# Seven of eight weight blocks tile by tile in the last column half of an encoder block's second feed-forward product

**Profile.** One profiled execution on the slowest core, in us unless ns is written; L12 is line 12 of the kernel. 1 busy time (PEld: TensorE's weight loads), 2 busy tenths in 40 slices (PEclk: granted clock), 3 DMA queues, 4 the chain that ended last, 5 costly groups with the idle time before them and its releaser, 6 DMA issues.

```text
span 1151.0 us, 15184 instructions; the slowest of 8 cores (1145.1 to 1151.0 us)
## 1 busy us (share of the span) xinstructions
PE 1122.4 (98%) x5390; PEld 518.7 (45%) x5498; DVE 515.5 (45%) x729; ACT 264.2 (23%) x426; POOL 129.8 (11%) x250
## 2 busy tenths in 40 slices
PE   6999999999999999999999999999999999999997
PEld 2544444444444444444443444444444444444444
DVE  0555465322248443512188446552222764342347
ACT  0324322211124333100011343221111343330000
POOL 4012200000011010100120121000000101000000
PEclk8999999999999999999999999999999999999999
DMA  9985686355555574774437439553434717544312
GB/s 135 182 134 122 133 139 114 63 83 83 92 84 100 97 125 78 110 123 73 74 84 178 101 91 178 94 101 47 72 66 75 127 37 123 82 81 81 64 47 110
DMA packets 47641, 114.54 MB, mean 100 GB/s; under 512 B 20560, under 2 KB 21072, under 8 KB 47056
## 3 DMA queue, kind: packets, MB, share of 16 engines
q0 software_dynamic: 24624, 88.36, 46.9%
q1 hardware_dynamic: 22944, 25.21, 8.0%
HBM read 189.33 MB, written 8.39 MB: 172 GB/s over the span
## 4 chain that ended last, share of the span: by engine, by line
PE 91%; DMA 6%; issue 1%; DVE 1%; POOL 0%; ACT 0%; DVEq 0%; POOLq 0%; ACTq 0%
PE ps L261 91%; DMA ring<-wblk 4%; DMA regR<-xT 1%; DVE regQ L829 0%; POOL ring L144 0%; DVE st L848 0%; DVE regQ L846 0%; DVE regP L505 0%; DVE t L488 0%; DVE t L490 0%; POOL regR L144 0%; DVE regQ L834 0%; ACT t L484 0%; DVE t L500 0%; DVEq L923 0%
## 5 line engine op out<-in xcount | busy, mean ns | idle before, releaser
L261 PE MATMUL ps<-regR,ring 128*128 128x512 bf16 x2879 | 656.9, 380 | 15.6 <-DMA regR<-xT 7.1
L261 PEld LDWEIGHTS ps<-regR,ring 128*128 128x128 bf16 x2944 | 285.9, 98 | 355.6 <-issue 22.8
L261 PE MATMUL ps<-ring,regP 128*128 128x512 bf16 (+1 forms) x1036 | 220.4, 373 | 1.1
L144 POOL DMA_DIRECT2D ring<-wblk x145 | 77.5, 540 | 760.3 <-PE ps L261 757.5
L261 PEld LDWEIGHTS ps<-ring,regP 128*128 128x128 bf16 x1056 | 103.3, 98 | 118.0
L261 PE MATMUL ps<-regP,ring 128*128 128x512 bf16 x628 | 147.3, 379 | 0.6
L796 DVE TENSOR_TENSOR regP<-t 128x512 bf16<-128x512 f32 x128 | 87.7, 691 | 117.1 <-ACT t L795 117.1
L795 ACT ACTIVATE t<-ps 128x512 f32<-128x512 f32 x128 | 75.9, 596 | 136.6 <-PE ps L261 125.0
L261 PEld LDWEIGHTS ps<-regP,ring 128*128 128x128 bf16 x640 | 62.6, 98 | 75.5
L846 DVE SCALAR_TENSOR_TENSOR regQ<-regQ,ps 128x512 f32<-128x512 f32 (+1 forms) x33 | 22.2, 671 | 132.3 <-PE ps L261 132.2
L499 ACT ACTIVATE t<-ps 128x512 f32<-128x512 f32 x48 | 28.2, 598 | 204.6 <-PE ps L261 195.9
(11 more groups left out here) (62 smaller groups left out, 551.9 us busy)
## 6 DMA issues: line engine op xcount, KB each, us to landing
ring<-wblk POOLq DMA_DIRECT2D x129, 512.0 KB, 7.5
bigW<-wbig POOLq DMA_DIRECT2D x4, 2048.0 KB, 22.1
regQ<-x SPq DMA_DIRECT2D x16, 512.0 KB, 4.9
y<-regQ SPq DMA_DIRECT2D x15, 512.0 KB, 3.4
ring<-wblk POOLq DMA_DIRECT2D x16, 384.0 KB, 10.0
regR<-xT POOLq DMA_DIRECT2D x8, 256.0 KB, 13.2
regR<-xT POOLq DMA_DIRECT2D x4, 512.0 KB, 14.0
t<-ln1g SPq DMA_DIRECT2D x2, 512.0 KB, 7.2
```

What stands on the lines that cost most here:

```text
L144: self.items.append(lambda e, out=out, in_=in_, sem=sem: e.dma_start(out=out, in_=in_, transpose=transpose).then_inc(sem, 16))
L261: return lambda e: e.matmul(out, lhsT=l, rhs=r, start=st, stop=sp_)
```

**Timings so far.**

- time, median of 3 runs (lowest to highest): 1152.09 us (1151.79 to 1156.9)
- the profiled execution's own time: 1152.53 us
- its span on the slowest core (all cores): 1151.0 us (1145.1 to 1151.0)
- TensorE busy: 1122.4 us, 98% of the span
- VectorE / ScalarE / GpSimd busy: 515.5 / 264.2 / 129.8 us
- chain of work that ended last: PE 91%, DMA 6%, issue 1%, DVE 1%
- granted TensorE clock by core: 0.995 to 0.998 of full speed

**Reference program.**

```python
p = jnp.einsum('bsd,dn->bsn', x, w_in[l])
# short gated convolution -> a; chunked spatial gating -> bb; gates g_a, g_b
mix = jnp.einsum('bsd,de->bse', g_a * y_a + g_b * y_b, w_o[l])
x = _layernorm(ALPHA * x + mix, ln1_g[l], ln1_b[l])
hid = jnp.square(jax.nn.relu(jnp.einsum('bsd,df->bsf', x, w_ff1[l])))
ffn = jnp.einsum('bsf,fd->bsd', hid, w_ff2[l])          # 4096 -> 1024
x = _layernorm(ALPHA * x + ffn, ln2_g[l], ln2_b[l])
```

**Modification.** The last column half of the last super-tile takes one block, instead of two, block by block, and seven, instead of six, tile by tile. There a tile's two LN2 passes stand directly behind the tile's own statistics in VectorE's order, where they stood behind the statistics of the next tile (for tile 6: behind the first quarter's matmuls of tile 7 in the order of the program). A tile's store takes the semaphore `tt`, and SyncE awaits the last eight stores one by one in the order of their issue, where it awaited every semaphore's last value at once.

```diff
-LB_END = 6
+LB_END = 7
...
-                out_toks.append(DMA(sp, y_d[r0:r0 + 128, cs_], rq[tt][:, cs_], rq_st[(tt + p) % 8], reads=[B, rqB[tt]]))
+                out_toks.append(DMA(sp, y_d[r0:r0 + 128, cs_], rq[tt][:, cs_], rq_st[(tt + p) % 8 if parts > 1 else tt], reads=[B, rqB[tt]]))
...
                 for tt in range(7 if split else 8):
                     f2_part(st, h, tt, list(range(8 - lb, 8)))
                     f2_drain(tt, h, None, split)
-                    if split and tt:
-                        ln2_final(st, tt - 1, 1, True)
+                    if split:
+                        ln2_final(st, tt, 1, True)
                 if split:
                     f2_part(st, h, 7, list(range(8)), 0)
-                    ln2_final(st, 6, 1, True)
                     f2_drain(7, h, 0, True)
                     f2_part(st, h, 7, list(range(8)), 1)
                     f2_drain(7, h, 1, True)
...
-        sp.wait(out_toks)
+        for tok in out_toks[-8:]:
+            sp.wait([tok])
```

**Predicted.** The prediction took TensorE, 98% busy, to bound the kernel. Its terms, +1.4 to +1.7 for the wait, -1.06 for the tail and -0 to 0.3 for the store waits, gave about +0.4 us: 1152.5 us, range 1150.5 to 1154.8.

**Effect.** New time over old: 1.0022, so close to no change.

| | before | after |
|---|---|---|
| median of 20 runs, us | 1152.66 | 1155.05 |
| ratio, 95% interval | | 1.0022 [1.0015, 1.0029] |
| span of the profiled execution, slowest core, us | 1151.0 (core 4) | 1153.1 (core 0) |

The kernel became slower by 0.22%, 2.5 us (1.7 to 3.3 by the interval), where +0.4 us had been forecast; the time lies just above the forecast range. Executions in which the cores of a die ran at a lower clock than the rest (two of the 20 after) count in the medians of this document, but not in its ratios.

The account below looks back on a forecast made before the run.

Parts of the forecast that it names:

- The tail: After TensorE's last matmul: tile 6's LN2 passes no longer delay the second quarter's drain, so 1.06 us come off.
- the order of the store waits: Behind the last store: SyncE's final waits in another order spare some waits, 0 to 0.3 us off, priced by no row.
- the stores' semaphore index: At the tile stores: the index comes out the same for every tile, so that line changes nothing.
- a new TensorE wait of 1.4 us, or nearer 1.7 with the signalling of the landing: After the first half: blocks wanted at about 1093.4 us, transfer runs to about 1094.8, adding 1.4 to 1.7 us.
- the strongest way to slower: Late blocks land some 3 us later and the wait lowers the clock: some 7 us, 1159 us; over 0.5% slower 0.03.

**Why the prediction was wrong: the wait was mis-sized, and the clock was not in the sum.**

**Main cause of the slowdown.** Taking one block instead of two block by block halves the work that TensorE has while the last two weight blocks load, from 12.1 to 6.04 us. These loads cannot be issued before TensorE has finished the first half, because they go into the ring slots of its last two blocks, and the second of them lands 6.9 to 8.2 us after its issue. A matmul group waits at its head for all its seven blocks, so TensorE stood still for 2.0 to 3.3 us on all eight cores, and on four of them the clock then fell from 2.4 to 1.2 GHz for about 3.4 us, which cost about 1.7 us more. With only the number of blocks changed the kernel took 1155.39 us against 1150.68 before (ratio 1.0041); with the waits of the first tile put in front of each block's own matmuls, and nothing else altered in the change, the loss was gone (0.9991, with the clock at 1.00 on all cores there). How much of the median's 2.5 us is the wait and how much the clock no run separates.

**What was right.** That the time moves by less than 0.5%. The mechanism: the prediction named this wait, its loads and its group. The tail: it forecast 1.06 us from moving tile 6's LN2 passes out of the way of the last drains and nothing to 0.3 us from the order of the store waits; the traces have 0.98 and 0.33 us, and these parts alone, without the new number of blocks, made the kernel faster (0.9986). And that the stores' semaphore index does not change: for a store of a whole tile both forms of the index give `tt`.

**The step that failed.** For the time that TensorE stands still between the two halves the prediction put "a new TensorE wait of 1.4 us, or nearer 1.7 with the signalling of the landing". It measured 2.0 to 3.3 us, for two reasons.

- The end of the load was read from the bytes moved on one core (the transfer tapering off at about 1094.8 us) instead of from its landing. On that same core the landing came 7.0 us after an issue at 1088.39, at 1095.4 us, 0.6 us behind that moment and about 0.5 us behind the last bytes, which moved until about 1094.9 us: a wait of 2.1 us. The Trainium skill says on the page "DMA: Bandwidth & Descriptors", section "Anatomy of one DMA — SWDGE (gpsimd) path", that the semaphore update waits until the last byte is confirmed in the target memory. The trace agrees, with the 0.5 us here.
- One core was taken for eight. Across the cores of the kernel before the second load took 6.9 to 9.1 us to land; less 4.85 us (the 6.04 us of the pass, less 1.05 us from the end of the half to the issue and 0.14 us from the landing to the next matmul), this gives waits of 2.1 to 4.3 us. The kernel's time is that of the slowest core, so the long landings count. In the profiled execution of the change the four cores with the longest waits (3.0 to 3.3 us) were the four with the longest spans; they had also come to this point 3 to 4 us later than the others.

**The term that was missing.** The fall of the clock stood at nothing in the sum; it was given only as part of the strongest way to slower, some 7 us together with a longer wait. It happened on four of eight cores of the change's profile, and on five of eight with the number of blocks changed alone, and cost about 1.7 us there; wait and clock together came to at most 4.95 us on a core. With 14 filler matmuls in the place of the wait it happened on none.

**The sum anew.** On a core that only waits, 3.3 us between the two halves less 1.3 of the tail, +2.0 us; on one that loses its clock as well, 4.95 less 1.3, +3.6 us. The measured 2.5 us lie between the two, which fits a median over executions in which now one kind of core ends last and now the other; which kind it was in each execution is not shown. The forecast also started low: it was counted from 1152.09 us, the median of three runs, where twenty runs gave 1152.66. Of the 2.55 us between the forecast 1152.5 and the measured 1155.05 us, 0.57 are this start and 1.98 the change.

**What to carry to other kernels.**

Before a loop is turned so that a group needs its last operand earlier, compare the time of the work left ahead of it with the landing time of the load, from issue to semaphore, on the slowest core and not with the end of its bytes on one. Where a group needs several blocks, a wait in front of each block's own matmuls let the same loads arrive in time here at no measured cost, on the core with the longest landing (10.0 us) only just. A wait of 2 to 3 us on TensorE is to be priced with a chance of half the clock behind it: here it came on 9 of 16 cores in the profiles of two kernels and cost about 1.7 us.

**What the runs showed of the hardware that was not expected.**

The clock's fall does not go by the length of the wait: in the change it came behind 2.1 and 2.3 us of idle time (cores 4 and 7) and not behind 3.2 and 3.3 (cores 5 and 6). Nor does it come at a fixed moment of it: in half-microsecond slices of the trace the clock fell some 0.2 us before work resumed on core 3, together with it on core 7, 0.3 us after it on core 0 and 1.3 us after it on core 4. The Trainium skill says on the page "TensorE: Matmul & The Clock Gate", section "What's actually happening", that the clock is set by how busy TensorE has been recently and that the moment of a change is not tied to the kernel's start; that waits of the same length end in both ways on different cores agrees with it.

SyncE's order of waits goes with 0.33 us at the very end. Where the semaphore of the last store was awaited first and the others after it, the end came 4.13 to 4.48 us after the start of the last pass over all cores (4.16 and 4.19 on the slowest); where it was awaited last, 3.76 to 4.05 us (3.81 to 3.86 on the slowest).

What stretches the landing of the same load from 6.9 to 9.1 us between cores (6.8 to 10.0 where each block was awaited by itself) was not tried and stays open.
